# Second attention: scores from high and low parts, and low parts moved to GpSimd

## What was changed

GpSimd copies each of the eight query tiles and two key tiles into fp32r (the high part) and subtracts that from the original (the low part), while the state-space stage runs; the places are ones whose contents have been used up by then (the rope table, the gate tiles Z, free columns of X). The scores are three products of these parts in place of one fp32 product. The eight low parts of the gated norm go from VectorE to GpSimd.

```diff
@@ -192,7 +192,8 @@
         w_lo = view("w_lo", [2, 2048], r_split + 16384, F32R)
         w_whole = view("w_whole", [2, 2048], r_split + 16384)
         const = view("const", [CONST_N], r_const)
-        modc = view("modc", [512], region(2048))
+        r_modc = region(2048)
+        modc = view("modc", [512], r_modc)
         vec = view("vec", [VEC_N], region(VEC_N * 4))
         cvec = view("cvec", [KD, 32], region(1024))
         mod = view("mod", [DEPTH, 48, 2], region(768))
@@ -284,6 +285,13 @@
         kroot = X[:, 6:8, LAT:T]
         qrowC = X[0:16, 0, LAT:T]
         ropeC = modc[:, :].rearrange("p (s t) -> p s t", s=2)
+        QlC = view("QlC", [KD, LAT], r_misc, F32R)
+        KlC = view("KlC", [2, T], r_misc + 10240, F32R)
+        Xr = view("Xr", [KD, T], r_x, F32R)
+        KhC = [Xr[:, 6:8, LAT:T], Xr[:, 4:6, LAT:T]]
+        QhZ = view("QhZ", [6, LAT], r_misc + 16384, F32R)
+        Qh0 = view("Qh0", [2, LAT], r_modc, F32R)
+        QhC = [Qh0[:, f, :] if f < 2 else QhZ[:, f - 2, :] for f in range(KD)]
         probC = view("probC", [3, 2, T], r_h)
         probTC = view("probTC", [2, 2, T], r_h + 12288)
 
@@ -668,6 +676,36 @@
             pool.wait_ge(s("pads_C"), 2)
             pool.wait_ge(s("aux_done"), 6)
             nc.gpsimd.memset(Xb[:, 4:6, 2 * LAT:2 * T], 0.0).then_inc(s("parts_zero"), 1)
+
+            def key_parts(g):
+
+                k = K2[:, g, :].rearrange("p (s t) -> p s t", s=2)
+                step(nc.gpsimd.tensor_copy(KhC[g], k))
+                nc.gpsimd.tensor_tensor(KlC[:, g, :].rearrange("p (s t) -> p s t", s=2), k, KhC[g].bitcast(F32),
+                                        ALU.subtract).then_inc(s("k_parts"), 1)
+
+            def query_parts(f):
+
+                step(nc.gpsimd.tensor_copy(QhC[f], Q[:, f, :]))
+                nc.gpsimd.tensor_tensor(QlC[:, f, :], Q[:, f, :], QhC[f].bitcast(F32), ALU.subtract)\
+                    .then_inc(s("q_parts"), 1)
+
+            pool.wait_ge(s("k2_ready"), 1)
+            pool.wait_ge(s("rows_ready"), 2)
+            key_parts(0)
+            pool.wait_ge(s("rope_done"), 10)
+            query_parts(0)
+            query_parts(1)
+            for f in range(2, KD):
+                pool.wait_ge(s("yg_ready"), f - 1)
+                query_parts(f)
+            pool.wait_ge(s("seg_mm"), 16)
+            key_parts(1)
+
+            for f in range(KD):
+                pool.wait_ge(s("mixC_hi_done"), f + 1)
+                nc.gpsimd.tensor_tensor(mixC_lo[:, 8 + f, :], yN[:, f, :], mixC_hi[:, 8 + f, :].bitcast(F32), ALU.subtract)\
+                    .then_inc(s("mixC_lo_done"), 1)
 
 
         @block.scalar
@@ -1826,11 +1864,6 @@
                         V_.scalar_tensor_tensor(out=yN[:, f, :], in0=XC[:, f, 0:LAT],
                                                 scalar=vec[:, GNG + f:GNG + f + 1], in1=yrs[:, :], op0=ALU.mult,
                                                 op1=ALU.mult).then_inc(s("yn_C"), 1)
-                if 3 <= p < 7:
-                    for f in (2 * p - 6, 2 * p - 5):
-                        dve.wait_ge(s("mixC_hi_done"), f + 1)
-                        V_.tensor_tensor(mixC_lo[:, 8 + f, :], yN[:, f, :], mixC_hi[:, 8 + f, :].bitcast(F32),
-                                         ALU.subtract).then_inc(s("mixC_lo_done"), 1)
 
             def softmax_pairs(v, u):
 
@@ -2703,10 +2736,16 @@
                 tile, t = p // 2, p % 2
                 if p >= 2:
                     pe.wait_ge(s("expC_done"), 2 * p - 2)
-                for e in range(2):
-                    rows_ = slice(64 * e, 64 * e + 64)
-                    mm(acc[:, 2 * ((p + 1) % 2) + e, :], Q[rows_, tile, t * P:(t + 1) * P], K2[rows_, tile // 4, :],
-                       start=True, stop=False, skip_group_check=True)
+                if t == 0:
+                    pe.wait_ge(s("q_parts"), tile + 1)
+                    pe.wait_ge(s("k_parts"), tile // 4 + 1)
+                q_hi, q_lo = QhC[tile][:, t * P:(t + 1) * P], QlC[:, tile, t * P:(t + 1) * P]
+                k_hi, k_lo = KhC[tile // 4], KlC[:, tile // 4, :]
+                for n_, (q_, k_) in enumerate(((q_hi, k_hi), (q_lo, k_hi), (q_hi, k_lo))):
+                    for e in range(2):
+                        rows_ = slice(64 * e, 64 * e + 64)
+                        mm(acc[:, 2 * ((p + 1) % 2) + e, :], q_[rows_], k_[rows_], start=(n_ == 0), stop=False,
+                           skip_group_check=True)
                 o = 1 - t
                 for e in range(2):
                     ins = mm(acc[:, 2 * ((p + 1) % 2) + e, o * P:(o + 1) * P], identB[:, :], maskB[:, t, :], start=False,
```

## The computation

```python
def odd_mixer(h, hc, ...):
    q, k, v, xbc, dtr, z = jnp.split(h @ w_in, cuts, axis=-1)
    ...
    q = apply_rope(rms_norm(heads(q, C_HEAD_DIM), q_g), cos, sin)
    k = apply_rope(rms_norm(heads(k, C_HEAD_DIM), k_g), cos, sin)
    ...
    attn = banded_block_attention(q, k, v, kc, vc, sink)
    ...
    ssm = rms_norm(y.reshape(b, L, D_INNER) * jax.nn.silu(z.astype(f32)), gnorm_g).astype(h.dtype)
    out = jnp.concatenate([attn, ssm], axis=-1) @ w_out
```

## The kernel as it stood

| | |
|---|---|
| device time, median of 3 | 1193.26 us |
| profiled execution, span | 1190.9 us |
| TensorE busy | 1151.1 us (97%) |
| VectorE busy | 688.0 us (58%) |
| ScalarE busy | 490.6 us (41%) |
| GpSimd busy | 8.5 us (1%), 16 instructions |
| TensorE on the chain that ended last | 76% |
| VectorE on the chain that ended last | 18% |

### Its profile

How to read it: one execution, slowest core, us unless ns; L and a number is a source line. 1 busy time by engine, 2 the same in 40 slices (tenths; PEclk the granted TensorE clock), 3 DMA queues, 4 the chain that set the end, 5 groups by cost and what they waited for, 6 DMA issues and landing times.

```text
span 1190.9 us, 17575 instructions
## 1 busy us (share of the span) xinstructions
PE 1151.1 (97%) x7174; PEld 930.1 (78%) x7174; DVE 688.0 (58%) x1156; ACT 490.6 (41%) x750; POOL 8.5 (1%) x16
## 2 busy tenths in 40 slices
PE   4999999999999999999999999999999999999998
PEld 3777766777588888888887767899565798998997
DVE  3499987854542333333223358887789645554455
ACT  4343235643443332222222333367268635443442
POOL 0100000000000000000000000000000000000000
PEclk9999999999999999999999999999999999999999
DMA  9745654025553213332223564244140157655551
GB/s 359 264 142 170 210 201 171 1 68 216 178 176 106 82 60 98 114 121 92 79 80 114 187 216 139 78 138 142 37 132 12 39 179 244 212 177 177 191 167 67
DMA packets 117838, 167.73 MB, mean 141 GB/s; under 512 B 4766, under 2 KB 102664, under 8 KB 113544
## 3 DMA queue, kind: packets, MB, share of 16 engines
q1 hardware_dynamic: 117334, 166.23, 41.9%
q10 hardware_dynamic: 433, 0.51, 0.1%
HBM read 164.37 MB, written 1.05 MB: 139 GB/s over the span
## 4 chain that ended last, share of the span: by engine, by line
PE 76%; DVE 18%; ACT 3%; issue 2%; DMA 1%; SPq 0%; ACTq 0%; DVEq 0%; POOL 0%
PE acc L2021 18%; PE acc L2022 18%; PE acc L2023 18%; DVE Y L1331 6%; DVE w_lo L617 2%; PE acc L2083 2%; PE acc L2085 1%; PE acc L2084 1%; PE pmod L1958 1%; PE p L2370 1%; PE p L2369 1%; PE p L2371 1%; PE p L1906 1%; DVE sm L1411 1%; DMA xin<-in_ctx 1%
## 5 line engine op out<-in xcount | busy, mean ns | idle before, releaser
L617 DVE TENSOR_TENSOR w_lo<-raw,w_hi 128x1024 fp32r<-128x1024 f32 x226 | 253.8, 1164 | 242.4 <-ACT w_hi L607 242.1
L607 ACT ACTIVATE w_hi<-raw 128x1024 fp32r<-128x1024 f32 (+1 forms) x228 | 216.9, 999 | 425.6 <-PE acc L2023 351.9
L2021 PE MATMUL acc<-Hhi,w_hi 128*128 128x512 f32 (+1 forms) x976 | 333.5, 342 | 6.1 <-POOL ptap L659 4.5
L2022 PE MATMUL acc<-Hlo,w_hi 128*128 128x512 f32 (+1 forms) x976 | 331.2, 339 | 0.0
L2023 PE MATMUL acc<-Hhi,w_lo 128*128 128x512 f32 (+1 forms) x976 | 331.2, 339 | 0.0
L2021 PEld LDWEIGHTS acc<-Hhi,w_hi 128*128 128x128 f32 x976 | 185.6, 190 | 31.7 <-issue 9.1
L2023 PEld LDWEIGHTS acc<-Hhi,w_lo 128*128 128x128 f32 x976 | 185.5, 190 | 20.3
L2022 PEld LDWEIGHTS acc<-Hlo,w_hi 128*128 128x128 f32 x976 | 185.6, 190 | 20.0
L2021 PE MATMUL acc<-hid_hi,w_hi 128*128 128x512 f32 x248 | 97.9, 395 | 0.1
L2022 PE MATMUL acc<-hid_lo,w_hi 128*128 128x512 f32 x248 | 96.6, 390 | 0.0
L2023 PE MATMUL acc<-hid_hi,w_lo 128*128 128x512 f32 x248 | 96.6, 389 | 0.0
(11 more groups left out here) (375 smaller groups left out, 1546.6 us busy)
## 6 DMA issues: line engine op xcount, KB each, us to landing
raw<-in_mod_w SPq DMA_DIRECT2D x48, 1024.0 KB, 5.2
raw<-in_ffn_w_in SPq DMA_DIRECT2D x44, 1024.0 KB, 5.1
raw<-in_od_w_in SPq DMA_DIRECT2D x15, 1024.0 KB, 5.3
raw<-in_ev_w_in SPq DMA_DIRECT2D x10, 1024.0 KB, 7.6
raw<-in_ffn_w_out SPq DMA_DIRECT2D x12, 768.0 KB, 4.5
raw<-in_od_w_out SPq DMA_DIRECT2D x8, 1024.0 KB, 5.4
raw<-in_ffn_w_out SPq DMA_DIRECT2D x8, 1024.0 KB, 5.1
raw<-in_ev_w_out SPq DMA_DIRECT2D x8, 768.0 KB, 6.4
```

What stands on the lines that cost most here:

```text
L607: nc.scalar.activation(w_hi[:, w % 2, c0:c1], raw[:, r % RAW_SLOTS, c0:c1], ACT.Copy)\
L617: nc.vector.tensor_tensor(w_lo[:, w % 2, c0:c1], raw[:, r % RAW_SLOTS, c0:c1], w_hi[:, w % 2, c0:c1].bitcast(F32), ALU.subtract).then_inc( ...
L2021: mm(outs[m], hi[:, j, cols], xh, start=(first and j == 0), stop=False)
L2022: mm(outs[m], hi[:, j, cols], xl, start=False, stop=False)
```

## Timing with the edit

Run time stayed within half a per cent, up by 0.34%.

The changed kernel took 1197.82 us (median of 6 runs, 1196.55 to 1198.95); the kernel before, beside it, 1193.57 us. The ratio is 1.0034, with a 95% interval of 1.0023 to 1.0046: slower by 4.2 us, with an interval of 2.7 to 5.5 us. Its six runs lie in two groups, 1196.55 to 1196.88 us and 1198.75 to 1198.95 us, and the profile is of the slowest of them, so its stretches can show more loss than the median has; no run of the first group was profiled, so what sets the groups apart stays open.

A forecast was written before the change was run, and what follows sets the result against it. The prediction took VectorE to hold the attention's pairs up to about 917 us, then TensorE to 933 us. Its sum, -2.7 - 0.6 + 1.0 = -2.3 us, gave 1190.9 us, range 1188.6 to 1193.8 us.

The forecast's parts named there:

- Eight low parts off VectorE's chain save 2.7 us: Attention up to about 917 us: eight low parts leave VectorE, 0.33 us each, nearly all on the chain, 2.7 us.
- GpSimd and VectorE disturb each other: 1 us: GpSimd works beside VectorE before the scores and again beside the normalisation: 1 us lost on VectorE's part of the chain.
- The three products save 0.40 us a pair, of which little can be cashed: Attention's scores: 0.66 us, 0.40 us less per pair; in five TensorE-held pairs 0.12 us each counted, 0.6 us in all.
- The way in which it was to end slower: VectorE loses 0.8 us per 1.29 us of GpSimd's work (18 us), half on the chain: 1195.6 us; chance of slower 0.15.

## Looking back

### Why the prediction was wrong

The main cause of the 4.2 us lost is the move of the gated norm's eight low parts to GpSimd, where they hold up VectorE's softmax. With only these put back on VectorE the changed kernel took 1194.20 us, 0.5 us over the kernel before and within its noise; with only these moved, and scores as before, it took 1195.85 us, 2.2 us over it.

**"Eight low parts off VectorE's chain save 2.7 us": failed, and it is the step that turned the result.** It took the 0.33 us of each off the chain, and they did leave VectorE. But GpSimd then took 1.41 us for two of them, beside the small operations of the softmax, which work on two columns. Two of those went from 0.15 to 0.69 us and from 0.16 to 0.56 us, about 1 us in one pass of the softmax, and two other engines wait for them: ScalarE's exponential takes its bias from there, and the turn on TensorE waits for the probabilities normalised behind it. Elsewhere the same work fell on the gated norm itself, where two operations went from 0.87 to 1.89 us. The chain lost what the move had saved, and more.

**What the prediction had no term for: TensorE's clock.** TensorE waited 2.0 and 2.1 us at two turns, and behind both waits its granted clock fell to half, 0.50 over the 3 us behind the first: a turn took 1.83 us where one behind a shorter wait takes 1.09, a values product 1.93 in place of 1.02. With TensorE given idle products of 1.89 us in these gaps, and VectorE held up just the same, the clock stayed at full and the kernel took 1195.94 us in place of 1197.82. So of the 3.7 us that the low parts' place is worth (4.25 less 0.51 us over the kernel before), about 2.0 us is the clock and 1.7 us VectorE's delay without it. That the filled kernel is still slow is what shows the second part. The split is good to about 1 us: the two losses over the kernel before that it is taken from have intervals of 2.7 to 5.5 us (changed) and 1.1 to 3.2 us (gaps filled).

The low parts moved alone cost 2.2 us and not 3.7. In their profile the clock fell once and not twice: the last two met another operation of VectorE, and TensorE waited only 1.07 us behind them. So the price hung on what each pair of low parts met, which the prediction did not look at.

**"GpSimd and VectorE disturb each other: 1 us" was right in kind and too small.** One sum for both places was the error. Query and key parts alone, with fp32 scores and the low parts on VectorE, cost 1.8 us of the median and 1.62 us of the chain: VectorE's sums of two decays went from 0.69 to about 1.2 us, four times. In the kernel before most of that stage's chain was TensorE's; in the changed kernel it is VectorE's from 865.6 to 883.8 us. One such sum of decays in the kernel before:

```profile
868.85 0.69 DVE L1774 TENSOR_TENSOR seg<-seg 128x512 f32<-128x512 f32 x1
```

and the same work in the timeline of the changed kernel:

```profile
874.48 0.47 DVE L1843 SCALAR_TENSOR_TENSOR XC<-XC,Dcol,acc 128x256 f32<-128x256 f32 x1
874.63 0.40 POOL L689 CAST QhZ<-Q 128x256 fp32r<-128x256 f32 x1 [2.19 <-DVE XC L1845]
874.99 0.43 DVE L1845 TENSOR_TENSOR XC<-XC,Z 128x256 f32<-128x256 f32 x1
875.11 0.90 POOL L690 TENSOR_TENSOR QlC<-Q,QhZ 128x256 fp32r<-128x256 f32 x1
875.33 1.22 DVE L1812 TENSOR_TENSOR seg<-seg 128x512 f32<-128x512 f32 x1
875.95 0.86 POOL L689 CAST QhZ<-Q 128x256 fp32r<-128x256 f32 x1
```

The operation with one input in PSUM (acc) keeps its 0.47 us beside GpSimd's cast of 0.40 us, while the sum of two SBUF tensors and the next cast, 0.40 us alone, both take about twice as long. The Trainium skill states this for two SBUF inputs in "SBUF — State Buffer", section "Who interferes with whom": "A DVE instruction with two SBUF inputs contends with a GpSimd instruction that reads SBUF". The trace agrees with it, 1.22 us for such a sum against 0.69. Two inputs are not the only case here: in the second gap of the attention an operation of two columns with one SBUF input took 0.66 us in place of 0.17.

**"The three products save 0.40 us a pair, of which little can be cashed" was right in what it gave and wrong in the step.** It counted three steps of 0.22 us. The products took 0.89 us a pair where TensorE holds the pace, against 1.06 us: 0.17 us. The second began 0.34 us after the first and the mask's product 0.33 us after the third, so two of the three steps were half as long again as counted. With the low parts on VectorE the attention took 57.19 us against 57.95 before, so the shorter scores gave 0.76 us of the chain, near the 0.6 us forecast, with the saving per pair under half of what was counted: that the totals agree is in part luck. By the medians it is 1.3 us (0.51 less 1.82), good to about 1 us.

**The way in which it was to end slower** (the disturbance falls on VectorE in full, 1195.6 us) had the right mechanism, but put nothing on the clock, and the time came out 2.2 us above even that. It also went by 18 us of work on GpSimd, where the prediction's own pieces make 20.8 us at the least (24 of 0.65 us and four of 1.29) and 23.0 us were measured.

### What to carry to other kernels

Before work goes to GpSimd, look at what VectorE does at that moment, not at how busy GpSimd is: a short operation on a chain of dependent steps can wait for nearly a whole GpSimd instruction (0.15 to 0.69 us here), and so loses far more than its own length. Eight subtractions of 0.33 us in VectorE's stream were cheaper than the same eight beside it. Where TensorE waits for such a chain, read the granted clock of the stretch behind the wait as well: the delay may be paid a second time there, and a run with idle products in the gap tells the two apart.

### What was not expected of the hardware

The granted clock fell to half inside a kernel in which TensorE was 96% busy, after two single waits of 2.0 and 2.1 us. It stood at 0.50 over the 3 us from 906 us, and at 0.66 and 0.77 over the two stretches of 3 us from 915 us. In the kernel with the low parts alone on GpSimd it fell after a wait of 1.83 us. With the low parts on VectorE the longest such wait was 1.1 us, and it did not fall there.
